# Low-rank products behind the inverse's seed products, and sigmoids behind the seed copies, in a chunked RWKV-7 state stage

## The diff under test

On TensorE `low_rank` moves from the end of a half to the next half, behind `inverse_seed`. `double(0)` then follows `couple(0)` directly, and `couple(1)` follows `double(0)`; behind these come `right_side`, `errors(0)`, `double(1)`, `errors(1)`. On ScalarE `rates` moves behind the copies of the seed, `copies(0)`. On VectorE `levels(1)` moves ahead of `errors(0)`. The waits of the last pass, behind the loop, are adapted.

```diff
@@ ScalarE, prologue
                 starts(0, at, 0)
-                rates(1, at, 1)
@@ ScalarE, body
                 e = 1 - d
                 copies(0, at)
+                rates(e, at, 1)
                 copies(1, at)
                 right_side(at)
...
                 starts(e, at, 1)
-                rates(d, at, 2)
@@ VectorE, body
                 levels(0, d, at)
                 running(e, at, 1)
                 key1(e, at, 1)
+                levels(1, d, at)
                 errors(0, at)
-                levels(1, d, at)
                 errors(1, at)
@@ TensorE, prologue
                 turn(0, at, 0)
-                low_rank(1, at, 1, 0)
@@ TensorE, right_side and errors
-            def right_side(e, at):
-                pe.wait_ge(S["sgu"], at("sgu", 1, 1) + START)
+            def right_side(e, at, ahead=1):
+                pe.wait_ge(S["sgu"], at("sgu", 1, ahead) + START)
...
-            def errors(g, e, at):
+            def errors(g, e, at, ahead=1):
                 if g == 0:
-                    pe.wait_ge(S["asg"], at("asg", 1, 1) + START)
+                    pe.wait_ge(S["asg"], at("asg", 1, ahead) + START)
@@ TensorE, body
                 inverse_seed(at)
+                low_rank(e, at, 1, i + d)
                 couple(0, at)
+                double(0, at)
+                couple(1, at)
                 right_side(e, at)
-                double(0, at)
                 errors(0, e, at)
-                couple(1, at)
+                double(1, at)
                 errors(1, e, at)
-                double(1, at)
                 outputs1(e, at)
...
                 turn(e, at, 1)
-                low_rank(d, at, 2, i + 1)
@@ TensorE, epilogue
-                right_side(1, at)
-                errors(0, 1, at)
-                errors(1, 1, at)
+                pe.wait_ge(S["trc"], at("trc", 3) + START)
+                pe.wait_ge(S["bonc"], at("bonc", 1) + START)
+                right_side(1, at, 0)
+                errors(0, 1, at, 0)
+                errors(1, 1, at, 0)
                 outputs1(1, at)
```

## The computation

```python
def _side_state(h, lp, latent):
    ...
    u = lp['rwkv_w0'][:, None, None, :] + jnp.einsum('btr,drc->dbtc', jnp.tanh(wd), lp['rwkv_w2'])
    w = jnp.exp(-jnp.exp(-jax.nn.softplus(-u.astype(jnp.float32)) - 0.5))
    a = jax.nn.sigmoid(lp['rwkv_a0'][:, None, None, :] + jnp.einsum('btr,drc->dbtc', ad, lp['rwkv_a2']))
    ...

def _rwkv7_scan(s0, w, k, v, kk, a, r=None):
    ...
    def step(s, xt):
        wt, kt, vt, kkt, at = xt[:5]
        sa = jnp.einsum('bhvk,bhk->bhv', s, -kkt)
        s = (s * wt[:, :, None, :] + sa[..., None] * (kkt * at)[:, :, None, :]
             + vt[..., None] * kt[:, :, None, :])
        ...
        return s, jnp.einsum('bhvk,bhk->bhv', s, xt[5])
    ...
```

## The kernel as it stood

| | |
|---|---|
| time, median of 3 | 4955.49 us (4953.42 to 4962.13) |
| the profiled execution's own time | 4957.77 us |
| its span | 4956.0 us |
| TensorE busy over the span | 4224.6 us (85%) |
| VectorE busy | 2297.6 us (46%) |
| ScalarE busy | 1958.7 us (40%) |
| mean granted TensorE clock | 0.929 |
| 1700 to 1739 us: TensorE, VectorE, ScalarE busy | 35.71, 26.53, 23.43 us |
| granted TensorE clock in those 39 us | 1.00 |

### Its profile

The page is one execution under the profiler, slowest core; times in us unless marked ns, Lnnn a source line. Parts: engine busy times, 40 slices in busy tenths (PEclk is TensorE's granted clock), DMA queues, the critical chain, the costliest instruction groups (busy, mean ns, idle before and its releaser), DMA issues. The chain is left out here.

```text
span 4956.0 us, 77358 instructions
## 1 busy us (share of the span) xinstructions
PE 4224.6 (85%) x29616; PEld 3561.7 (72%) x29616; DVE 2297.6 (46%) x3350; ACT 1958.7 (40%) x2956; POOL 503.1 (10%) x463
## 2 busy tenths in 40 slices
PE   6899999996229999999999968598946999999992
PEld 5788888885018888888888857476835888888882
DVE  4000000001656666666666658543564444444444
ACT  5111111112425655556555623511313444444443
POOL 0000000000121111111111103321001000000000
PEclk8999999998659999999999989599968999999996
DMA  7111121223641111211112133765416666666667
GB/s 281 68 69 69 68 76 64 76 76 106 244 159 47 46 46 50 58 46 46 46 48 59 46 111 103 195 228 184 161 50 246 214 220 208 207 216 216 216 207 271
DMA packets 348335, 637.78 MB, mean 129 GB/s; under 512 B 41772, under 2 KB 271636, under 8 KB 317896
## 3 DMA queue, kind: packets, MB, share of 16 engines
q1 hardware_dynamic: 328744, 542.95, 32.5%
q0 software_dynamic: 19488, 93.46, 5.8%
HBM read 474.92 MB, written 161.42 MB: 128 GB/s over the span
## 5 line engine op out<-in xcount | busy, mean ns | idle before, releaser
L106 PE MATMUL zp__acc<-prh__hT_hi,zp__wh 128*128 128x512 f32 (+1 forms) x1616 | 614.7, 380 | 9.4 <-DVE zp__wl L2381 9.4
L107 PE MATMUL zp__acc<-prh__hT_hi,zp__wl 128*128 128x512 f32 (+1 forms) x1616 | 614.6, 380 | 0.0
L108 PE MATMUL zp__acc<-prh__hT_lo,zp__wh 128*128 128x512 f32 (+1 forms) x1616 | 614.3, 380 | 0.0
L2040 DVE TENSOR_TENSOR exp__wl<-exp__raw,exp__wh 128x4096 fp32r<-128x4096 f32 x97 | 429.1, 4424 | 330.7 <-ACT exp__wh L1992 330.7
L2381 DVE TENSOR_TENSOR zp__wl<-zp__w,zp__wh 128x1024 fp32r<-128x1024 f32 x48 | 58.9, 1226 | 1009.5 <-ACT zp__wh L2360 1009.5
L1992 ACT ACTIVATE exp__wh<-exp__raw 128x4096 fp32r<-128x4096 f32 x97 | 352.2, 3631 | 291.3 <-PE exp__acc L108 191.6
L2369 ACT ACTIVATE zp__zo<-zp__acc 128x512 f32<-128x512 f32 (+1 forms) x202 | 117.0, 579 | 883.8 <-PE zp__acc L108 883.8
L106 PE MATMUL exp__acc<-exp__wh,exp__xh 128*128 128x512 f32 x1024 | 401.5, 392 | 2.5 <-DVE exp__xl L2045 2.5
L107 PE MATMUL exp__acc<-exp__wh,exp__xl 128*128 128x512 f32 x1024 | 399.2, 390 | 0.0
L108 PE MATMUL exp__acc<-exp__wl,exp__xh 128*128 128x512 f32 x1024 | 399.1, 390 | 0.0
L106 PEld LDWEIGHTS zp__acc<-prh__hT_hi,zp__wh 128*128 128x128 f32 x1616 | 305.1, 189 | 67.1 <-DVE zp__wl L2381 9.7
(11 more groups left out here) (422 smaller groups left out, 8263.5 us busy)
## 6 DMA issues: line engine op xcount, KB each, us to landing
exp__raw<-in_w_x SPq DMA_DIRECT2D x98, 2048.0 KB, 7.8
s_zT<-zp__zo SPq DMA_DIRECT2D x28, 1024.0 KB, 4.5
zp__w<-in_w_z SPq DMA_DIRECT2D x48, 512.0 KB, 5.3
s_zT<-zp__zo SPq DMA_DIRECT2D x18, 1152.0 KB, 5.0
nrm__w<-in_w_mod POOLq DMA_DIRECT2D x16, 1024.0 KB, 7.7
brp__gate<-s_zT SPq DMA_DIRECT2D x32, 512.0 KB, 4.7
rch__X<-s_zT SPq DMA_DIRECT2D x14, 1024.0 KB, 6.6
rwc__kS<-s_kS SPq DMA_DIRECT2D x39, 256.0 KB, 3.0
```

The costliest lines, as they stand in the source:

```text
L106: pe.matmul(out, sh, mh, start=first, stop=False)
L107: pe.matmul(out, sl, mh, start=False, stop=False)
L108: return pe.matmul(out, sh, ml, start=False, stop=last)
L2040: ve.tensor_tensor(wl[s][:, :, :], raw[s][:, :, :], wh[s][:, :, :], ALU.subtract).then_inc(w_lo, 1)
```

## Forecast, written ahead of the run

The prediction took TensorE to set the pace of the chunked state stage, 36 like halves. Net 0.7 + 0.45 - 0.34 = 0.8 us a half, times 36 = 29 us: 4955 + 28 = 4983 us, range 4964 to 4998 us.

## On the chip

Run time went up by 1.7%.

| | before | after |
|---|---|---|
| time, median of four | 4958.81 us (4953.42 to 4962.13) | 5042.06 us (5041.48 to 5045.33) |
| ratio to before, 95% interval | 1 | 1.017 (1.0153 to 1.0188) |
| span of the profiled execution | 4956.0 us | 5039.7 us |
| TensorE busy over the span | 4224.6 us | 4272.8 us |
| one repeating half of the stage | 38.78 us | 40.90 us |

What follows compares the result with a forecast made beforehand.

Steps and rivals of the forecast that it cites:

- TensorE sets the pace, and VectorE's chain of masks and seeds doesn't depend on the low-rank products.: Chunked state stage: TensorE works almost without a break over 36 like halves; VectorE's second seed stays at 1517.37 plus 0.42 us.
- TensorE would stand idle there instead.: Ahead of the second group's seed products: without the low-rank products TensorE idles, as these can't start before about 1517.85 us.
- The seeds end near 1518.3 and the low-rank products, 2.0 us by their rows, at 1520.3.: Ahead of couple 0: seed products end 0.6 us earlier, low-rank products cover the 0.85 us Tb wait; couple 0 ends unchanged, about 1520.7.
- The new order's waits behind couple 0 and double 0, less the one ahead of the second errors, cost 0.8 us a half net.: TensorE waits 0.7 us for VectorE's level mask and 0.45 for double 0's Tb copies, less 0.34: 0.8 us a half.
- The later levels stay as they were.: Levels after the first two in each half: they keep their order and their waits.
- The way to a faster kernel, in which the waits vanish with nothing in their place,: Second seed doesn't hold TensorE; waits of 0.66, 0.85 and 0.34 us vanish, 1.85 us times 36, about 4889 us; faster 0.09.

## Looking back

### Why the direction was right and the size a third of the truth

The main cause of the loss is TensorE's clock. With the low-rank products moved away, TensorE stands idle in front of the second group's seed products, for 0.7 and 1.2 us with a single 512-column product between them. In that hole the granted clock falls from 1.00 to 0.50 (2.4 to 1.2 GHz), in all halves but the first, where the wait is shorter, and the seed and low-rank products behind it run slow: 1.91 us for a group that took 1.14. With eight spare products, whose results nobody reads, put into the hole, and the wait for VectorE's seed left as it was, the clock stayed at 1.00, and the kernel took 4988 us against 5042 us. That gave back 1.40 of the 2.12 us that a half had lost.

This is what the Trainium skill tells in "TensorE: Matmul & The Clock Gate", section "HAM oscillation — how this bites in real kernels": a wait that comes back in each round of a loop can bring the clock down each time, so that every round begins slow. The trace agrees, with 0.50 behind the hole in 35 of 36 halves. The waits in that section's example are transfers of 3 to 5 us; here 0.7 and 1.2 us with one product between them were enough, and the measurement decides. It didn't happen every time either: with the low-rank products and the sigmoids moved and the order of the levels left as before, the clock fell at the same two waits in 27 halves and stayed at 1.00 in 8.

Point by point, with times on the clock of the kernel before (the same place of the half comes 4.18 us earlier in the changed kernel's trace, so 4.18 is added to its times):

- **TensorE sets the pace, and VectorE's chain of masks and seeds doesn't depend on the low-rank products.** Right. The second seed ended at the same place in the half, and the second group's seed products started at 1517.85 us, where they had been forecast.
- **TensorE would stand idle there instead.** Right, but what the idle time does to the clock was put at nothing, without a reason. That was the mistake.
- **The seeds end near 1518.3 and the low-rank products, 2.0 us by their rows, at 1520.3.** This step failed. The 2.0 us were read from rows at full clock, while the change itself puts these products right behind a hole. They started at 1518.68, 0.4 us late behind slow seed products, and took 2.8 us, so that couple 0 could start only at 1521.50 and not at 1520.3: 1.2 us late. With the spare products in the hole it started at 1520.09.
- **The new order's waits behind couple 0 and double 0, less the one ahead of the second errors, cost 0.8 us a half net.** Right in mechanism and nearly in size: the 0.34 us wait went, and waits for VectorE's mask and the copies came. With the clock held up by the spare products, the changed kernel lost 0.72 us a half; the kernel before with the new order alone lost 0.54 us (4981 us in all).
- **The later levels stay as they were.** Right: from the first product of the outputs, where the later levels begin, to the next bonus product it takes 24.9 us in the changed kernel and 25.0 before.
- **The way to a faster kernel, in which the waits vanish with nothing in their place,** had no part in the result. The waits for the bonus copy and the seed copies did vanish, but the wait for the second seed took their place, as the prediction held.

The sum was 0.8 us a half, 29 us (added as 28); it should have been 0.72 + 1.40 = 2.12 us a half, 76 us. Outside the repeating halves the end of the stage grew by 5.4 us (from the last bonus product to the last output copy 37.2 us against 31.8): TensorE waits 3.49 us there in one piece where the last low-rank products had been, and goes on at half clock (2.05 us for a product group that took 1.16). The remaining 2 us lie outside this, 4.9 us less ahead of the loop and 6.9 us more behind this stage. They weren't looked into, and four runs of the kernel before lie 8.7 us apart.

What else was tried and tells of the order on ScalarE: with the low-rank products ahead of the seeds again and the rest of the change kept, the kernel took 4996 us at full clock, more than the 4981 us of the new order alone. The two differ in where the sigmoids and their 1.28 us table load stand on ScalarE. Behind the seed copies they hold up the copies of double 0, and TensorE waited 0.97 us for those in front of couple 1.

### What to carry to other kernels

When work is taken out of a stretch in which TensorE would otherwise wait for another engine, look at what comes right behind that stretch: durations read at full clock don't hold there if the clock falls, as it did here. Price such a move twice, by the length of the hole and by the products behind it at half clock, and check the granted clock of short stretches, since 0.96 as the mean of a half hides 3 us at 0.50. In this kernel independent products were worth most where the dependent chain left a gap, and eight useless ones there cost less than the gap. They didn't make the change pay, though: with them it is still 29 us slower than the kernel before.

### What the runs showed of the hardware

I hadn't expected so short a hole to matter. Gaps of 0.7 and 1.2 us, with one product of 0.39 us between them, brought the granted clock to 0.50 in 35 of 36 halves of the changed kernel, and it stayed there for about 3 us although TensorE was busy without a break. Gaps of 0.66 and 0.85 us with 2 us of products between them didn't, in any half of the kernel before. But the gaps alone don't decide it: with the order of the levels as before and the moves kept, the same two gaps left the clock at 1.00 in 8 of 35 halves, and such a half took 39.14 us where the halves between them took 40.1 to 40.9. What sets these halves apart isn't shown. The fall comes late in the hole: 1.00 until 1513.0, 0.71 on average in the next 0.6 us, then 0.50.

Also, eight spare products of 512 columns in bfloat16 took 2.05 us together (0.81 and 1.24) and fitted into the hole without delaying the seed products behind it.
